# Token-major modulation of the last 14 tiles, a shorter root on GpSimd, and three early loads in a two-layer hybrid trunk

## The diff under test

Five things in one diff.

- The mask and the sinks of attention C are loaded by the projection block, with buffers of their own, no longer at the start of the attention block.
- The second projection's norm weights and its first six tiles are loaded at the end of the first layer's output block, into a ring of six buffers at a fixed place (three before).
- The TAIL tiles are scaled and shifted while tokens lie on the partitions: two VectorE instructions with scale and shift as rows (made once, at the start of the second projection, with 16 small float32 products and four copies), then transposed as bfloat16, and copied out of PSUM in two pieces.
- The inverse root of each token's mean square, in both layers, is two GpSimd instructions (add, then power -0.5), no longer nine on VectorE; the division by 1024 goes into the scale of the square.
- Names of semaphores in two stages are shared, so that their number does not grow.

```diff
@@ proj
-        xt = c.ring("xt", [128, D], F32, 3)
+        NX = 6 if l else 3
+        if l:
+            xt, wc, wd = self.xt1, self.wc1, self.wd1
...
+        if any(tail):
+            rcol, rows = c("rcol", [128, 2, 8, 128], F32), c("rows", [128, 2, D], F32)
+            hb = c.ring("hb", [128, D], BF16, 2)
+        def normed(q, i):
+            if i >= 0 and tail[i]:
+                q.wait_ge(xmd, nt[i] + 1)
+            elif i >= 0:
+                q.wait_ge(xnd, i + 1)
@@ proj, sp
+                if l and i < NX:
+                    continue
+                normed(q, i - NX)
...
+            q.e.dma_start(out=C['msk'], in_=self.cmask_d).then_inc(*C['m_in'].up(16))
+            q.e.dma_start(out=C['es'], in_=L['sinkb']).then_inc(*C['m_in'].up(16))
@@ proj, act
+            for b in range(4 if any(tail) else 0):
+                q.wait_ge(rowm, b + 1)
+                q.e.activation(out=rows[:, b // 2, (b % 2) * 512:(b % 2 + 1) * 512], in_=MM[b], func=AF.Copy).then_inc(*rowd.up())
...
-                elif k == 2:
-                    q.wait_ge(rms, 9 * (i + 1))
+                elif k == 2 and head[i]:
+                    q.wait_ge(rms, 2 * (i + 1))
...
+                        if tail[i]:
+                            a = q.e.activation(out=hT[i % 3][:, hf * 4:(hf + 1) * 4, :].rearrange("p k t -> p (k t)"),
+                                               in_=TP[hf].bitcast(BF16)[:, 0:512], func=AF.Copy)
+                        for kk in range(0 if tail[i] else 4):
@@ proj, pe
+                            if tail[i]:
+                                t = q.e.transpose(out=TP[hf].bitcast(BF16)[:, kk * 128:(kk + 1) * 128],
+                                                  in_=hb[i % 2][:, cols], identity=self.ident_b)
@@ proj, dve
+            if any(tail):
+                q.e.tensor_copy(out=rcol[:, 0], in_=bc(Am[:, :, 0:1], [128, 8, 128])).then_inc(*rowc.up())
+                q.e.tensor_copy(out=rcol[:, 1], in_=bc(modT[:, 0:8, 0:1], [128, 8, 128])).then_inc(*rowc.up())
...
-                    self.rsqrt1(q, rms, 9 * i + 1, s[:, 1:2], s[:, 2:3], s[:, 3:4])
+                if k == 2 and tail[i]:
...
+                    q.e.scalar_tensor_tensor(out=xn[i % 2], in0=xt[i % NX], scalar=st[i % 4][:, 2:3], in1=rows[:, 0, :],
+                                             op0=ALU.mult, op1=ALU.mult).then_inc(*xsc.up())
+                    q.wait_ge(xsc, nt[i] + 1)
+                    q.e.tensor_tensor(out=hb[i % 2], in0=xn[i % 2], in1=rows[:, 1, :], op=ALU.add).then_inc(*xmd.up())
@@ proj, pool
+                if k == 1:
+                    q.wait_ge(half, 1)
+                    q.wait_ge(sq, i + 1)
+                    normed(q, i - 4)
+                    q.wait_ge(rms, 2 * i)
+                    q.e.tensor_single_scalar(out=st[i % 4][:, 1:2], in_=st[i % 4][:, 0:1], scalar=EPS,
+                                             op=ALU.add).then_inc(*rms.up())
+                    q.wait_ge(rms, 2 * i + 1)
+                    q.e.tensor_tensor(out=st[i % 4][:, 2:3], in0=st[i % 4][:, 1:2], in1=mh, op=ALU.pow).then_inc(*rms.up())
@@ attn_c
-            q.e.dma_start(out=msk, in_=self.cmask_d).then_inc(*m_in.up(16))
-            q.e.dma_start(out=es, in_=L['sinkb']).then_inc(*m_in.up(16))
@@ outp, sp
+            if not last:
+                q.e.dma_start(out=self.wc1, in_=self.L[l + 1]['wc']).then_inc(*S('normw_in').up(16))
+                q.e.dma_start(out=self.wd1, in_=self.L[l + 1]['wd']).then_inc(*S('normw_in').up(16))
+                for i in range(6):
+                    q.wait_ge(xst[i % 3], 16 * (i // 3 + 1))
+                    q.e.dma_start(out=self.xt1[i], in_=self.X1[i * 128:(i + 1) * 128, :]).then_inc(*S('x_in%d' % i).up(16))
```

More of the change, by code:

```diff
@@ L34 @@
 WB_AT = SB1 - 8 * PW * 2
-C_AT = 145856
+C_AT = 145920
+X_AT = WB_AT - 6 * 4096 - 3584
 class Sig:
@@ L179, in __init__ @@
         self.top = c.off
+        c = Carve(nc, "1", X_AT, WB_AT)
+        self.xt1, self.wc1, self.wd1 = c.ring("xt", [128, D], F32, 6), c("wc", [128, 384], F32), c("wd", [128, 512], F32)
     def din(self, name, shape, dtype=F32):
@@ L292, in proj @@
         xsrc = self.xin if l == 0 else self.X1
-        c = Carve(self.nc, "_p%d" % l, self.top, WB_AT)
-        wc, wd = c("wc", [128, 384], F32), c("wd", [128, 512], F32)
-        xt = c.ring("xt", [128, D], F32, 3)
+        c = Carve(self.nc, "_p%d" % l, self.top, X_AT if l else WB_AT)
+        NX = 6 if l else 3
+        if l:
+            xt, wc, wd = self.xt1, self.wc1, self.wd1
+        else:
+            xt, wc, wd = c.ring("xt", [128, D], F32, NX), c("wc", [128, 384], F32), c("wd", [128, 512], F32)
         junk = c("junk", [128, D], BF16)
@@ L298, in proj @@
         hT = c.ring("hT", [128, 8, 128], BF16, 3)
-        st = c.ring("stat", [128, 8], F32, 4)
+        st, mh = c.ring("stat", [128, 8], F32, 4), c("minushalf", [128, 1], F32)
         raw = c.ring("raw", [128, 896], F32, 3)
@@ L331, in proj @@
         head = [k != TAIL for k in kinds]
+        tail = [k == TAIL for k in kinds]
+        nt = [sum(tail[:i]) for i in range(n + 1)]
+        if any(tail):
[6 more added lines that the diff above has]
+                q.wait_ge(xnd, i + 1)
         hr = [sum(head[:i]) for i in range(n + 1)]
@@ L347, in proj @@
         nw_in = S('normw_in')
-        x_in = [S('x_in%d' % i) for i in range(3)]
+        x_in = [S('x_in%d' % i) for i in range(NX)]
         cs_in = [S('cs_in%d' % i) for i in range(3)]
         sq, rms, xnd = S('x_sq'), S('x_rms'), S('x_normed')
+        half, rowc, rowm, rowd = S('half'), S('row_col'), S('row_mm'), S('row_out')
+        xsc, xmd = S('x_scaled'), S('x_modulated')
         xT, hTd, mm, mmlr = S('x_transposed'), S('hT_ready'), S('proj_mm'), S('lr_mm')
@@ L357, in proj, with arrived @@
         st1 = [S('store_T%d' % i) for i in range(2)]
+        def arrived(q, i):
+            q.wait_ge_base(x_in[i]) if l else q.wait_ge(x_in[i % NX], 16 * (i // NX + 1))
         def steps():
@@ L365, in sp @@
         def sp(q):
-            q.e.dma_start(out=wc, in_=L['wc']).then_inc(*nw_in.up(16))
-            q.e.dma_start(out=wd, in_=L['wd']).then_inc(*nw_in.up(16))
+            if l == 0:
+                q.e.dma_start(out=wc, in_=L['wc']).then_inc(*nw_in.up(16))
+                q.e.dma_start(out=wd, in_=L['wd']).then_inc(*nw_in.up(16))
             for i, (gi, t0, n4, i4) in enumerate(items):
@@ L377, in sp @@
                         "(i p) c -> p i c", p=128)).then_inc(*cs_in[g % 3].up(16))
-                q.wait_ge(xnd, i - 2)
+                if l and i < NX:
+                    continue
+                normed(q, i - NX)
                 u0 = (t0 + i4) * 128
-                q.e.dma_start(out=xt[i % 3], in_=xsrc[u0:u0 + 128, :]).then_inc(*x_in[i % 3].up(16))
+                q.e.dma_start(out=xt[i % NX], in_=xsrc[u0:u0 + 128, :]).then_inc(*x_in[i % NX].up(16))
+            if l == DEPTH - 1:
+                q.wait_ge(mm, len(chunk))
+                q.wait_ge(mmlr, n)
+            q.e.dma_start(out=C['msk'], in_=self.cmask_d).then_inc(*C['m_in'].up(16))
+            q.e.dma_start(out=C['es'], in_=L['sinkb']).then_inc(*C['m_in'].up(16))
             for j in range(len(C['cuts']) - 1 if l == DEPTH - 1 else len(C['cuts']) - 2):
                 gl = C['group'][j]
-                if l == DEPTH - 1:
-                    q.wait_ge(mm, len(chunk))
-                    q.wait_ge(mmlr, n)
                 q.wait_ge(st1[gl % 2], before(gl + 2, T_stores))
@@ L402, in act @@
                 if k == 0:
-                    q.wait_ge(x_in[i % 3], 16 * (i // 3 + 1))
+                    q.wait_ge(x_in[i % NX], 16 * (i // NX)) if l and i >= NX else arrived(q, i)
                     q.wait_ge(sq, i)
-                    q.e.activation(out=junk, in_=xt[i % 3], func=AF.Square,
+                    q.e.activation(out=junk, in_=xt[i % NX], func=AF.Square, scale=1.0 / 32,
                                    accum_out=st[i % 4][:, 0:1]).then_inc(*sq.up())
-                elif k == 2:
-                    q.wait_ge(rms, 9 * (i + 1))
+                elif k == 2 and head[i]:
+                    q.wait_ge(rms, 2 * (i + 1))
                     q.wait_ge(xT, 2 * (i - 1))
-                    q.e.activation(out=xn[i % 2], in_=xt[i % 3], func=AF.Identity,
+                    q.e.activation(out=xn[i % 2], in_=xt[i % NX], func=AF.Identity,
                                    scale=st[i % 4][:, 2:3]).then_inc(*xnd.up())
@@ L413, in act @@
                     q.wait_ge(mmlr, i - 2)
[L414 to L418, removed]
+                    for hf in range(2):
+                        q.wait_ge(xT, 2 * i + hf + 1)
+                        if tail[i]:
+                            a = q.e.activation(out=hT[i % 3][:, hf * 4:(hf + 1) * 4, :].rearrange("p k t -> p (k t)"),
+                                               in_=TP[hf].bitcast(BF16)[:, 0:512], func=AF.Copy)
+                        for kk in range(0 if tail[i] else 4):
+                            kc = hf * 4 + kk
```

(54 more changed lines are left out.)

## What the kernel has to compute

```python
def hybrid_layer(x, ctx, c, c_ctx, ...):
    shift_l, scale_l, gate_l = jnp.split(jax.nn.silu(c) @ ada_w + ada_b, 3, axis=-1)
    ...
    h_l = rms_norm(x, norm_w) * (1.0 + scale_l[:, None, :]) + shift_l[:, None, :]
    h_c = rms_norm(ctx, norm_w) * (1.0 + scale_c) + shift_c
    pl, pc = split_proj(h_l @ w_in), split_proj(h_c @ w_in)      # 3104 columns
    a_l, a_c = gla_mixer(...)      # gated linear attention
    b_l      = fourier_mix(...)    # 2-D Fourier mixing
    c_l, c_c = swa_mixer(...)      # windowed attention with sinks
    d_l, d_c = na_mixer(...)       # 2-D neighbourhood attention
    y_l = jnp.concatenate([a_l * silu(a_g), b_l * silu(b_g), c_l * silu(c_g), d_l * silu(d_g)], -1) @ w_out
    x = x + gate_l[:, None, :] * y_l
    ...                            # the same for ctx, in the first layer only
```

## Where the time went without the edit

| what | value |
|---|---|
| time, median of 3 runs | 2007.03 us (2006.72 to 2010.86) |
| profiled execution: its time / span of the slowest core | 2014.39 us / 2012.9 us |
| spans of the 8 cores | 1978.3 to 2012.9 us |
| busy: PE, ACT, DVE, POOL | 1594.0, 1200.6, 1169.5, 422.3 us |
| first projection, 128 to 500 us: PE, ACT, DVE, POOL busy | 352.19, 255.40, 245.74, 152.62 of 372 us; granted clock 0.99 |
| second projection, 1290 to 1350 us: the same | 60.00, 42.94, 37.02, 20.28 of 60 us; granted clock 1.00 |
| second projection, TAIL tiles, 1550 to 1570 us: the same | 15.61, 18.18, 4.58, 4.36 of 20 us; granted clock 0.84 |
| first layer's projection, 8 weight products per 512 columns | 378 ns mean of one matmul (both layers) |
| modulation pieces out of PSUM | 544, mean 445 ns, 193.7 us in all |

### Profiler output for the unedited kernel

One profiled execution on the slowest core, in us unless ns is written; L12 is line 12 of the kernel. 1 busy time (PEld: TensorE's weight loads), 2 busy tenths in 40 slices (PEclk: granted clock), 3 DMA queues, 4 the chain that ended last, 5 costly groups with the idle time before them and its releaser, 6 DMA issues. The chain is left out here.

```text
span 2012.9 us, 43361 instructions; the slowest of 8 cores (1978.3 to 2012.9 us)
## 1 busy us (share of the span) xinstructions
PE 1594.0 (79%) x13398; PEld 902.9 (45%) x13398; DVE 1169.5 (58%) x3528; ACT 1200.6 (60%) x2516; POOL 422.3 (21%) x565
## 2 busy tenths in 40 slices
PE   7299999989838897998284996799996678772868
PEld 1144544444424455742174543354544435451734
DVE  0136666666644586979473664366776135786635
ACT  0176666766449888956461221767777778864512
POOL 0014444434530100012010111034445101000011
PEclk9599999999959899569557998899998988655579
DMA  9823444435387502125396897234433375102377
GB/s 274 158 78 101 99 109 103 86 90 133 73 201 217 155 19 56 53 75 161 100 209 167 292 323 249 91 101 110 107 109 118 106 220 138 33 2 52 87 214 272
DMA packets 149832, 268.75 MB, mean 134 GB/s; under 512 B 26116, under 2 KB 96888, under 8 KB 147368
## 3 DMA queue, kind: packets, MB, share of 16 engines
q1 hardware_dynamic: 121176, 166.31, 28.6%
q0 software_dynamic: 28432, 99.67, 19.3%
HBM read 197.48 MB, written 84.31 MB: 140 GB/s over the span
## 5 line engine op out<-in xcount | busy, mean ns | idle before, releaser
L484 PE MATMUL psb<-Wb,hT_p 128*128 128x512 bf16 (+2 forms) x2752 | 600.7, 378 | 24.8 <-ACT sA_p L433 24.5
L484 PEld LDWEIGHTS psb<-Wb,hT_p 128*128 128x128 bf16 x2752 | 272.0, 99 | 330.7 <-issue 43.8
L418 ACT ACTIVATE hT_p<-psb,modT,Amod 128x128 bf16<-128x128 f32 x544 | 193.7, 445 | 0.0
L1610 PE MATMUL psb<-Wo_o,yT_o 128*128 128x512 bf16 x800 | 184.5, 385 | 3.0 <-DMA Wo_o<-wo 2.9
L927 ACT ACTIVATE dPT_d<-psb 128x1024 bf16<-128x1024 f32 (+1 forms) x196 | 160.3, 900 | 24.0 <-PE psb L894 23.4
L1582 ACT ACTIVATE yT_o<-psb 128x1024 bf16<-128x1024 bf16 x50 | 51.2, 1023 | 170.0 <-PE psb L1597 170.0
L470 PE MATMUL psb<-ident_f_sb,xn_p 128*128 128x128 f32 x544 | 80.1, 290 | 83.3 <-ACT xn_p L410 59.0
L593 POOL TENSOR_TENSOR cqk_p<-nrm_p,wc_p 128x384 f32<-128x384 f32 x54 | 60.4, 1118 | 323.7 <-DVE nrm_p L546 314.6
L1638 DVE TENSOR_TENSOR tg_o<-psb,GB_o 128x512 f32<-128x512 f32 x100 | 69.1, 691 | 96.3 <-PE psb L1610 96.3
L1610 PEld LDWEIGHTS psb<-Wo_o,yT_o 128*128 128x128 bf16 x800 | 77.1, 99 | 89.5 <-issue 8.7
L470 PEld LDWEIGHTS psb<-ident_f_sb,xn_p 128*128 128x128 f32 x544 | 62.8, 149 | 89.4 <-issue 88.3
(11 more groups left out here) (184 smaller groups left out, 3284.3 us busy)
## 6 DMA issues: line engine op xcount, KB each, us to landing
xt_p<-xin SPq DMA_DIRECT2D x34, 512.0 KB, 4.0
oxt_o<-xin SPq DMA_DIRECT2D x34, 512.0 KB, 7.9
X<-xo_o POOLq DMA_DIRECT2D x34, 512.0 KB, 8.1
xt_p<-X SPq DMA_DIRECT2D x34, 512.0 KB, 3.6
yt_o<-Ymix SPq DMA_DIRECT2D x50, 256.0 KB, 8.8
Wb<-wp POOLq DMA_DIRECT2D x16, 776.0 KB, 27.4
adaw_m<-ada_w SPq DMA_DIRECT2D x8, 1536.0 KB, 11.7
Gs<-sG_p POOLq DMA_DIRECT2D x12, 1024.0 KB, 6.3
```

The lines of the kernel that those rows point to most:

```text
L418: a = q.e.activation(out=hT[i % 3][:, kc, :], in_=TP[half][:, kk * 128:(kk + 1) * 128], func=AF.Identity, scale=Am[:, kc, mi:mi + 1], bias ...
L484: m = q.e.matmul(MM[g % 4][:, 0:c1 - c0], lhsT=hT[i % 3][:, kc, :], rhs=Wb[:, kc, c0:c1], start=(kc == 0), stop=(kc == 7))
L1610: m = q.e.matmul(MM[g % 6], lhsT=yT[i % 3][:, k, :], rhs=Wo[:, k, h * 512:(h + 1) * 512], start=(k == 0), stop=(k == 7))
```

## Expected

TensorE was taken to bound the full tiles, so gains come elsewhere: 20 (tail) + 8 (second projection's start) + 14 (attentions) = 42 us, less a few for late values and a low clock: 1969 us, range 1955 to 1988.

## On the chip

New time over old: 0.9851, so faster.

The changed kernel takes 1979.53 us (median of 4 runs, 1974.73 to 1980.74), the kernel before 2008.28 us beside it; the ratio is 0.9851, with a 95% interval of 0.983 to 0.9872. So it is 1.5% faster, 29 us, where 38 us were forecast. In some executions, whatever the kernel, the cores of one die run at a lower granted clock and take some per cent longer; such runs stand in no ratio of this document, and since the traced execution of the run with the root on VectorE was one of them, its stages are read from the four cores of the other die alone. The profiled execution took 1978.47 us, its slowest core 1976.3 us, the other cores 1951.1 us and more.

The account below looks back on a forecast made before the run.

Parts of the forecast that it names:

- Full tiles are set by TensorE, and the root moves nothing there: Full tiles of both projections: TensorE sets the pace (60.00 us busy of 60 in the second); the shorter root gains nothing.
- The tail gains 20 us, since ScalarE sets its pace and about 4 us a tile remain: TAIL tiles: ScalarE sets the pace; a tile falls from 5.8 to about 4 us, 20 us for all 14.
- The start of the second projection gains 8 us, with 4 us for the rows of scale and shift: Second projection's start: 7 us of first-tile wait gained, rows cost some 4; with the second wait about 8 us left.
- the second wait of 3.57 us: Second projection's start: ScalarE's wait for the fourth tile, 3.57 us, counted as gained.
- The two attention starts gain 14 us: Attention starts: first product waits behind the sinks' load; about 7 us go, and as much in the first layer.
- The 8 us: Second attention: block starts at 1614.28, first product runs at 1622.30, behind the sinks' load; about 7 us expected to go.
- The way to end slower: Head tiles: GpSimd's late root holds ScalarE's evictions, so TensorE, about 1 us in each of 54; near 2020 us; slower 0.06.

## Looking back

### Why the prediction was right or wrong

The main cause of the 29 us is two things. The tail, the stretch of the second projection with the last 14 tiles, got 12.4 us shorter (115.5 to 103.1 us, mean of the 8 cores): with the short root and the token-major form both undone 8.1 us of it came back. And the mask and sinks loaded ahead took 8.4 us off the starts of the two attentions, of which 8.1 us came back when only that load was put back. Against these stand 5.0 us lost at the end of the first output stage. The forecast of 1969 us was right in direction and 10 us too low. Its three terms, 20 for the tail, 8 for the start of the second projection and 14 for the attentions, came to 18.7 us instead of 42: 12.4 and 8.4 gained, and 2.1 lost at the start and just before it. That the kernel still gained 29 us owes 6.5 us to the first projection, which the forecast had put at nothing; that part was luck.

- *Full tiles are set by TensorE, and the root moves nothing there.* Right for the second projection: 210.0 us before, 210.1 after. In the first one the body, from the first weight product to the last eviction, is 6.5 us shorter (432.3 to 425.8), and the cause of this is open. TensorE does not set that stretch alone: ScalarE's squares wait there for input tiles, and the body goes with that wait. Over the traced executions a core whose squares wait under 5 us has a body of 416 to 420 us, one whose squares wait 15 us or more has 430 us or more. The mean wait of the eight cores was 16.1 us before, 10.3 after, and 9.9 to 12.5 in five runs of the changed kernel with a part undone. Only one execution of the kernel before was traced, but it was no odd one: its cores took 1991.0 us on average, those of eight others beside the experiments 1983.8 to 1996.3. With the root back on VectorE the body was 421.7 us, with root and form both as before 425.7 us, with the mask and sinks loaded late 428.5 us, so neither of the two parts that touch the first projection explains it by itself; both were never undone together, and why the tiles came sooner was not found.

- *The tail gains 20 us, since ScalarE sets its pace and about 4 us a tile remain.* This step failed as a sum and in its cause. The pace of the steady tiles was better than said: 3.28 us from square to square where it was 5.79, with TensorE as the limit (busy 15.52 of 16 us). But the first tiles share VectorE and GpSimd with the last heads' norm and rotation, and there ScalarE is not the limit. The forecast took some 5 us off for that (14 tiles at 1.8 us make 25, of which it counted 20), but those steps did not gain less, they lost. The scaling and the shift put 2.28 and 1.43 us of VectorE between the heads' steps, GpSimd's rotations grew from 0.59 to 1.57 us beside them, and the six steps with the last heads took 61.5 us, 55.6 before and 52.2 with the token-major form alone undone. So the form loses 9.3 us there and gains 13.7 behind. With the old form for just the first four of the 14 tiles these steps took 52.6 us, the tail fell from 103.1 to 94.0 us, and the kernel took 1972.51 us. Added in this order, the 12.4 us are 4.3 from the ring of six input buffers (by exclusion: without the early loads, or without the early mask, the tail stayed at 103.1 us), 3.7 from the short root and 4.4 from the token-major form; in another order the shares differ. The forecast gave the first two no part at all, though the short root is what makes the form pay: with the root on VectorE, and the form kept, the tail was 117.9 us, longer than before.

- *The start of the second projection gains 8 us, with 4 us for the rows of scale and shift.* The forecast's own terms, 7 less 4 and the second wait of 3.57 us, make about 7. The rows were mis-sized: without them, and with the early loads kept, the start is 11.7 us, with them 19.5 us, so they cost 7.8 us. The two copies on VectorE took 2.44 and 1.54 us, the small float32 products 6.29 us. The loads that the early load was to hide would have been hidden behind the rows anyway: with the tiles loaded by the block itself the start was 19.6 us.

- *Missed altogether:* the early load has a price where it is issued. Four or five of its six tile loads of 512 KB are still in flight when the output stage's last store is issued, this store lands in 7.3 us instead of 2.9 us on the slowest core, and since the block ends only then, the next one starts 5.0 us later (11.7 us behind the store's issue, 6.7 before). With the early load taken out the gap was 6.8 us again and the last stores took 3.0 us; in all three kernels the next block began 3.8 us behind the landing. Beside the rows the early load thus loses 5 us. Without them it gains: gap and start together were 29.1 us before (6.7 and 22.4) and 23.2 us with the early load and no rows (11.5 and 11.7).

- *The two attention starts gain 14 us.* The mechanism was right, the size too large: 5.5 us in the second, 2.9 us in the first. The 8 us were read at one start, on one core, and taken for both. At the first one the load took only 2.9 us from the block's start (582.96 us) to ScalarE's release (585.82 us). TensorE's first product, one that does not read the mask, came 3.0 us behind the block's start there and comes 0.3 us behind it after (576.93 to 577.23 us), so the load had no more than that to give.

- *The way to end slower,* GpSimd's root coming late and holding ScalarE, did not occur in the full tiles: the root is 0.22 and 0.57 us of GpSimd, ScalarE never waits for it there, and TensorE's idle time behind ScalarE's evictions fell from 24.5 to 14.4 us on the slowest core of each. In the tail, where VectorE takes the root, it did come late behind rotations and store issues, for up to 4.24 us, as in this line of the timeline after:

```profile
1559.97 1.28 DVE L565 SCALAR_TENSOR_TENSOR xn_p<-xt,stat_p,rows_p 128x1024 f32<-128x1024 f32 x1 [4.24 <-POOL stat_p L630]
```

By its stages the changed kernel holds two losses inside its gain. The token-major form with its rows costs 3.4 us in sum, as the kernel without it shows (4.4 us more in the tail, 7.8 us less at the start), and the early load 5 us beside those rows. Of the whole program's length, which varies with the wait for tiles in the first projection, only 1.6 and 2.6 us of this showed.

### What to carry to other kernels

An early load belongs in a sum twice: once where it is awaited, and once where it is in flight, above all if a block ends on stores at that time. Work moved off the engine that sets the pace of a steady stretch must be checked against the stretch next to it, where other engines set it; here six drain steps lost 9.3 of the 13.7 us that the steps behind them gained. A start that is read on one core at one place is no measure for another place with the same code.

### What the runs showed of the hardware

VectorE and GpSimd lengthened each other's instructions here when they overlapped and VectorE's read two inputs from SBUF. A VectorE scaling of 128x1024 float32 took 1.28 us in the steady tail and 2.28 us beside GpSimd's products; GpSimd's rotation of 128x192 took 0.59 us beside VectorE instructions with one input and 1.57 us beside the scaling or the shift. The Trainium skill, page "SBUF — State Buffer", states in its section "Who interferes with whom" that a VectorE instruction with two SBUF inputs contends with a GpSimd instruction that reads SBUF, and in its section "Summary: rules for kernel authors" that the second one to issue blocks until the first finishes. The traces here agree: each of the two is longer (by 1.00 and 0.98 us) by a little less than what was left of the other's instruction when it began (1.19 and 1.13 us), and where GpSimd's product ran beside VectorE's reduction, which has one input, both kept their length (1.38 and 1.07 us). One input is no safeguard for every VectorE instruction: with the old form kept for the first four of the 14 tiles, a TENSOR_SCALAR of 128x14 took 0.60 us beside the rotation, and 0.17 us elsewhere.

A store of 512 KB landed in 6.4 to 9.4 us on the eight cores while four or five loads of 512 KB of the same core were still in flight; without them it took 2.9 to 3.1 us.
